# Four of eight experts computed with 96 token slots in two passes of plain float32 in place of 128 slots in a split product

**Trace summary.** How to read it: one execution, slowest core, us unless ns; L and a number is a source line. 1 busy time by engine, 2 the same in 40 slices (tenths; PEclk the granted TensorE clock), 3 DMA queues, 4 the chain that set the end, 5 groups by cost and what they waited for, 6 DMA issues and landing times.

```text
span 1313.0 us, 18084 instructions
## 1 busy us (share of the span) xinstructions
PE 1283.3 (98%) x7215; PEld 981.8 (75%) x7215; DVE 860.4 (66%) x1003; ACT 709.4 (54%) x866; POOL 40.0 (3%) x59
## 2 busy tenths in 40 slices
PE   8999999999999999999999999999999999999897
PEld 8879999989888788733588888874357888887333
DVE  5976554565576799710499989982039998999100
ACT  6455444445435678600478777870047887787100
POOL 5500000010000000000000000000000000000000
PEclk9999999999999999999999999999999999999999
DMA  8398555644325599999999999999999999999897
GB/s 280 120 319 284 178 182 191 193 160 139 119 97 176 209 353 384 338 382 402 408 409 406 405 409 409 402 392 346 402 409 409 407 403 409 409 402 402 315 405 284
DMA packets 149859, 418.49 MB, mean 319 GB/s; under 512 B 9168, under 2 KB 48776, under 8 KB 149768
## 3 DMA queue, kind: packets, MB, share of 16 engines
q1 hardware_dynamic: 149544, 416.72, 84.3%
q10 hardware_dynamic: 224, 0.54, 0.1%
HBM read 416.19 MB, written 1.05 MB: 318 GB/s over the span
## 4 chain that ended last, share of the span: by engine, by line
PE 84%; DVE 6%; DMA 3%; SPq 3%; ACT 2%; issue 1%; DVEq 0%; ACTq 0%
PE bank L978 22%; PE bank L980 21%; PE bank L979 21%; PE bank L1317 10%; PE bank L1410 3%; DMA ring<-in_moe_w_gate 3%; DVE wlo L527 2%; SPq L587 2%; DVE arena L507 1%; PE bank L1348 1%; PE bank L1267 1%; ACT whi L521 1%; PE bank L1440 0%; DMA ring<-in_ev_w_in 0%; PE bank L1276 0%
## 5 line engine op out<-in xcount | busy, mean ns | idle before, releaser
L527 DVE TENSOR_TENSOR wlo<-ring,whi 128x1024 fp32r<-128x1024 f32 x538 | 647.3, 1232 | 133.9 <-ACT whi L521 125.9
L521 ACT ACTIVATE whi<-ring 128x1024 fp32r<-128x1024 f32 x538 | 563.2, 1061 | 181.9 <-PE bank L980 168.9
L978 PE MATMUL bank<-whi,xhi 128*128 128x512 f32 x624 | 248.2, 398 | 4.0 <-DVE wlo L527 3.8
L980 PE MATMUL bank<-whi,xlo 128*128 128x512 f32 x624 | 244.1, 391 | 0.0
L979 PE MATMUL bank<-wlo,xhi 128*128 128x512 f32 x624 | 243.7, 390 | 0.0
L978 PE MATMUL bank<-xhi,whi 128*128 128x256 f32 x608 | 174.1, 286 | 3.7 <-DVE wlo L527 1.7
L979 PE MATMUL bank<-xlo,whi 128*128 128x256 f32 x608 | 172.2, 283 | 0.0
L980 PE MATMUL bank<-xhi,wlo 128*128 128x256 f32 x608 | 172.2, 283 | 0.0
L1317 PE MATMUL bank<-ring,arena 128*64 128x512 f32 (+1 forms) x768 | 150.3, 546 | 3.2 <-issue 3.2
L978 PE MATMUL bank<-whi,hhi 128*128 128x512 f32 x384 | 150.9, 393 | 1.5 <-DVE wlo L527 1.5
L979 PE MATMUL bank<-wlo,hhi 128*128 128x512 f32 x384 | 149.6, 390 | 0.0
(11 more groups left out here) (252 smaller groups left out, 965.3 us busy)
## 6 DMA issues: line engine op xcount, KB each, us to landing
ring<-in_moe_w_gate SPq DMA_DIRECT2D x112, 1024.0 KB, 14.7
ring<-in_moe_w_up SPq DMA_DIRECT2D x112, 1024.0 KB, 14.0
ring<-in_moe_w_down SPq DMA_DIRECT2D x112, 1024.0 KB, 13.9
ring<-in_od_w_in SPq DMA_DIRECT2D x12, 1024.0 KB, 5.2
ring<-in_ffn_w_gate SPq DMA_DIRECT2D x11, 1024.0 KB, 7.8
ring<-in_ffn_w_up SPq DMA_DIRECT2D x11, 1024.0 KB, 6.5
ring<-in_ffn_w_down SPq DMA_DIRECT2D x11, 1024.0 KB, 4.9
ring<-in_ev_w_in SPq DMA_DIRECT2D x6, 1024.0 KB, 9.3
```

The source lines that it names most:

```text
L521: eng.activation(split_half(whi, u, h), raw_half(u, h), ACT.Copy).then_inc(hi_ready, 1)
L527: eng.tensor_tensor(split_half(wlo, u, h), raw_half(u, h), split_half(whi, u, h).bitcast(F32), ALU.subtract).then_inc(lo_ready, 1)
L978: pe.matmul(dst, lhs[0], rhs[0], start=start, stop=False)
L980: return pe.matmul(dst, lhs[1], rhs[0], start=False, stop=stop)
```

**Old kernel.**

| what | value |
|---|---|
| median of 3 runs | 1313.47 us (1311.62 to 1313.82) |
| profiled execution: time, span | 1314.87 us, 1313.0 us |
| TensorE (PE) busy | 1283.3 us, 98% |
| VectorE (DVE) busy | 860.4 us, 66% |
| ScalarE (ACT) busy | 709.4 us, 54% |
| granted TensorE clock, mean | 0.995 |
| HBM read | 416.19 MB, 318 GB/s over the span |

**Reference program.**

```python
def swiglu(h, w_gate, w_up, w_down):
    return (jax.nn.silu(h @ w_gate) * (h @ w_up)) @ w_down

def moe_swiglu(h, router_w, router_b, w_gate, w_up, w_down):
    Bn, S, D = h.shape
    ht = h.reshape(Bn * S, D)
    logits = (ht @ router_w).astype(jnp.float32) + router_b.astype(jnp.float32)
    top_val, top_idx = lax.top_k(logits, TOP_K)
    gates = jax.nn.softmax(top_val, axis=-1)
    combine = jnp.sum(jax.nn.one_hot(top_idx, N_EXPERTS, dtype=jnp.float32) * gates[..., None], axis=1)
    out = jnp.zeros_like(ht)
    for e in range(N_EXPERTS):
        out = out + combine[:, e:e + 1] * swiglu(ht, w_gate[e], w_up[e], w_down[e])
    return out.reshape(Bn, S, D)
```

**Patch.** Four full places become places of a new kind, "three", with 96 slots, 64 and 32: the order is three, half, three, full, half, three, three, half. A three place does not split weights. Each group of units (those of one gate, up or down step, two or four) passes the array twice: the first 64 slots with two column tiles of 64, the other 32 with four column tiles of 32, on different columns of the weights. The order of the two passes is turned from group to group. A buffer is free once the second pass has read it. The scatter adds the two parts in the accumulator. TensorE's branch moves behind the last expert, the further passes become sixteen, and the output is stored in four pieces.

```diff
-KINDS = ("full", "half", "full", "full", "half", "full", "full", "half")
-SLOTS = {"full": 128, "half": 64}
+KINDS = ("three", "half", "three", "full", "half", "three", "three", "half")
+SLOTS = {"full": 128, "three": 96, "half": 64}
...
+        xt = grow[:, 0:DT * SLOTS["three"]].rearrange("p (k n) -> p k n", n=SLOTS["three"])
...
+        act64, act32 = act[:, 0, :], act[:, 1, 0:256]
+        ehid64, ehid32 = ehid[:, 0, :], ehid[:, 1, 0:256]
+        hT64, hT32, y32 = hT[:, 0, :], hT[:, 1, 0:256], hT[:, 1, 256:512]
...
+                        sp.wait_ge(half_read if holder.kind == "half" else three_read, holder.reads(n_))
...
-            splits_to(2 * MOE + 2)
+            splits_to(2 * MOE)
...
+            def gathered_columns(p):
+                for h in range(2):
+                    s.wait_ge(three_gathered, 2 * p.three + h + 1)
+                    s.activation(xt[:, 4 * h:4 * h + 4, :].rearrange("p k n -> p (k n)"),
+                                 bank[(7, 3)[h]][:, 0:4 * SLOTS["three"]], ACT.Copy).then_inc(three_x, 1)
...
+            def gather_columns(p):
+
+                n_ = SLOTS["three"]
+                pe.wait_ge(disp_ready, 2 * p.turn + 2)
+                for h in range(2):
+                    for c in range(4):
+                        for t in range(TT):
+                            d = 4 * h + c
+                            mm = pe.matmul(bank[(7, 3)[h]][:, c * n_:(c + 1) * n_], normed[:, t, d * P:(d + 1) * P],
+                                           disp[:, t, 64:64 + n_], start=(t == 0), stop=(t == TT - 1))
+                    mm.then_inc(three_gathered, 1)
...
+            three_order = [(0, 1)]
+
+            def three_passes(p, units, product, middle=None):
+
+                for n_, part in enumerate(three_order[0]):
+                    if n_ and middle is not None:
+                        middle()
+                    for g, u in enumerate(units):
+                        if n_ == 0:
+                            pe.wait_ge(loaded[(MOE + u) % RING], p.loads(u))
+                        mm = product(part, g, u)
+                        if n_:
+                            mm.then_inc(three_read, 1)
+                three_order[0] = three_order[0][::-1]
+
+            def three_wide(p, at, sc, b, middle=None, taken=False):
+
+                n_, w = wide_units(sc), columns[sc][1]
+                k = DT // n_
+
+                def product(part, g, u):
+                    if taken and part == 0 and (k * g) % 4 == 0:
+                        pe.wait_ge(three_x, 2 * p.three + k * g // 4 + 1)
+                    for r in range(k):
+                        kk = k * g + r
+                        lhs = xt[:, kk, (0, 64)[part]:(64, 96)[part]]
+                        m, c = (64, 32)[part], w // (2, 4)[part]
+                        for q in range((2, 4)[part]):
+                            mm = pe.matmul(bank[b + part][m * q:m * q + m, 0:c], lhs,
+                                           view(MOE + u, k)[:, r, c * q:c * q + c], start=(kk == 0), stop=(kk == DT - 1))
+                    return mm
+
+                three_passes(p, [at[sc] + g for g in range(n_)], product, middle)
...
+            def three_expert(p, after_it):
+
+                def turn_hidden64(sc):
+                    pe.wait_ge(three_hid, 2 * p.step(sc) + 1)
+                    if sc >= 1:
+                        pe.wait_ge(three_hT, 2 * p.step(sc))
+                    for f in range(columns[sc][1] // (2 * P)):
+                        mm = pe.transpose(bank[6][:, f * P:(f + 1) * P], ehid64[:, f * P:(f + 1) * P], ident[:, :])
+                    mm.then_inc(three_hidT, 1)
+
+                def turn_hidden32(sc):
+                    w = columns[sc][1]
+                    at = w // 2 if sc == NS - 1 else 0
+                    pe.wait_ge(three_hid, 2 * p.step(sc) + 2)
+                    if sc < NS - 1:
+                        pe.wait_ge(three_hT, 2 * p.step(sc) + 1)
+                    for f in range(w // (4 * P)):
+                        mm = pe.transpose(bank[6][:, at + f * P:at + (f + 1) * P], ehid32[:, f * P:(f + 1) * P], ident[:, :])
+                    mm.then_inc(three_hidT, 1)
+
+                def down(sc):
+                    w = columns[sc][1]
+
+                    def product(part, g, u):
+                        for k in range(2):
+                            f, n_ = 2 * g + k, w // ((2, 4)[part] * P)
+                            m, c = (64, 32)[part], D // (2, 4)[part]
+                            at = f % n_ * P + m * (f // n_)
+                            for q in range((2, 4)[part]):
+                                mm = pe.matmul(bank[4 + part][m * q:m * q + m, 0:c], (hT64, hT32)[part][:, at:at + m],
+                                               view(MOE + u, 2)[:, k, c * q:c * q + c], start=(sc == 0 and f == 0),
+                                               stop=(sc == NS - 1 and f == w // P - 1))
+                        return mm
+
+                    return [down_at[sc] + g for g in range(w // (2 * P))], product
+
+                three_wide(p, up_at, 0, 2)
+                for sc in range(1, NS):
+                    pe.wait_ge(three_act, 2 * p.step(sc))
+                    three_wide(p, gate_at, sc, 0)
+                    if sc == 1:
+                        pe.wait_ge(three_hid, 2 * p.step(1))
+                        if p.turn:
+                            pe.wait_ge(added, p.turn * 4)
+                        turn_slots(p)
+                    turn_hidden64(sc - 1)
+                    pe.wait_ge(three_hid, 2 * p.step(sc))
+                    three_wide(p, up_at, sc, 2, middle=lambda: turn_hidden32(sc - 1))
+                    if sc == 1:
+                        pe.wait_ge(dispT_ready, 2 * p.turn + 2)
+                    pe.wait_ge(three_hT, 2 * p.step(sc))
+                    three_passes(p, *down(sc - 1))
+                turn_hidden64(NS - 1)
+                turn_hidden32(NS - 1)
+                if after_it is not None:
+                    take(after_it)
+                pe.wait_ge(three_hT, 2 * p.step(NS))
+                half_next = after_it is not None and after_it.kind == "half"
+                three_passes(p, *down(NS - 1), (lambda: turn_rows(after_it)) if half_next else None)
+                if after_it is not None:
+                    first_wide(after_it)
+                pe.wait_ge(three_y, 2 * p.three + 2)
+                for t in range(TT):
+                    for h in range(2):
+                        pe.matmul(bank[4 + 2 * h + t][:, :], dispT32[64 * h:64 * h + 64, t, :], ys[64 * h:64 * h + 64, :],
+                                  start=True, stop=False).then_inc(three_part, 1)
+                for first in range(2):
+                    pe.wait_ge(three_part, 8 * p.three + 4 * first + 4)
+                    for t in range(TT):
+                        for h in range(2):
+                            c = (first + t) % 2
+                            q = 2 * h + c
+                            mm = pe.matmul(bank[4 + 2 * h + t][:, 256 * c:256 * c + 256], dispT4[32 * q:32 * q + 32, t, :],
+                                           y32[32 * q:32 * q + 32, :], start=False, stop=(first == 1))
+                            mm.then_inc(scattered if first else three_part, 1)
+
+            def expert(p, after_it, final=True):
+                {"full": full_expert, "three": three_expert, "half": half_expert}[p.kind](p, after_it)
+
+            for i in range(NE):
+                expert(places[i], places[i + 1] if i + 1 < NE else None)
+
+            def begin(p):
+                pe.wait_ge(added, p.turn * 4)
+                gather(p)
+                first_wide(p)
+
+            more = overflow(pe)
+            with pe.If(more == 1):
+                further(pe, begin, expert)
...
-            for h in range(2):
-                sp.wait_ge(out_ready, 2 * h + 2)
-                sp.dma_start(out[0][:, h * 512:(h + 1) * 512].rearrange("(t p) d -> p t d", p=P),
-                             resid[:, :, h * 512:(h + 1) * 512]).then_inc(out_stored, 16)
-            sp.wait_ge(out_stored, 32)
+            for n_ in range(2 * TT):
+                h, t = n_ // TT, n_ % TT
+                sp.wait_ge(out_ready, n_ + 1)
+                sp.dma_start(out[0][t * P:(t + 1) * P, h * 512:(h + 1) * 512],
+                             resid[:, t, h * 512:(h + 1) * 512]).then_inc(out_stored, 16)
+            sp.wait_ge(out_stored, 16 * 2 * TT)
...
+            def repeated(kind, t, at, base):
+                ins = d.tensor_scalar(disp[:, t, 0:P].rearrange("p (a b) -> p a b", a=2),
+                                      iota[:, base:base + 64].unsqueeze(1).to_broadcast([P, 2, 64]), at, None, ALU.is_equal)
+                if kind == "three":
+                    ins = d.tensor_scalar(disp[:, t, P:2 * P].rearrange("p (a b) -> p a b", a=4),
```

(113 more changed lines are left out.)

130 lines of the change are left out of this document (83 added, 47 removed).

**Outcome.** Run time went down by 0.56%.

The median fell from 1313.12 us to 1305.73 us (six runs each, 1303.36 to 1307.81); the ratio is 0.9944 with an interval of 0.9932 to 0.9955, so 7.4 us faster. I had forecast 1319 us. The time lies inside the stated range of 1299 to 1338 us, but on the side that I gave a chance of 0.32. The profiled execution spans 1303.6 us, at a mean granted clock of 0.998.

The account below looks back on a forecast made before the run. TensorE was taken to bound the kernel in the experts, the weight stream close behind. 1313.5 + 16 - 10 + 6 gave about 1325, lowered to 1319 us for partly overlapping terms; range 1299 to 1338 us.

Parts of the forecast that it names:

- the side that I gave a chance of 0.32: Whole kernel: faster than before, chance 0.32; strongest way there: quarter pass keeps 55 ns, changes of size hidden, about 1298 us.
- the split chain: Between a half expert and the next, and at the first expert: some 2.3 us given back three times.
- 4 us longer: Each three expert against a full one: product 5 us less, added costs about 2, 4 and 3 us; 16 us in all.
- The rate of the new product: Three expert, per unit: 1.76 us for the 64-slot pass and 0.88 us at best for the 32-slot pass, 2.64 us together.
- The old one: Full expert's product: ten units in 27.7 us, so 2.77 us each.
- The costs against it: Three expert: short quarters about 2 us, doubled turning of slots and longer scatter about 4, changes of tile size about 3.
- quarters of 128 columns: Short quarters in four units of a three expert: about 2 us more.
- changes of tile size: Three expert: twelve changes at 0.15 to 0.3 us each, about 3 us more.
- The branch: TensorE's branch: its 3.15 us given back in full, part of the 10 us taken off.
- The stream's cost: Weight loads: first pass takes units at 1.76 us, they land at 2.57; 3 us after two half experts, 6 us added.
- an overlap of the terms: Final sum: the added terms overlap in part, so about 1325 became 1319 us.

**Why the prediction was wrong.**

**The main cause.** The kernel became 7.4 us faster (ratio 0.9944) mainly because its first expert no longer waits for VectorE. With the new kind in the first place alone the ratio was 0.9938, the whole gain; with all places as before and everything else of the change kept it was 0.9997, no gain. Before, VectorE sorted the experts for 3.9 us while TensorE ran through the split halves that it had, stood 2.3 us, and then worked at a mean granted clock of 0.77 for the next 7.4 us. The new kind reads the ring as it is, so nothing waits for the sort. From the start of the first product to the first turning of slots, the first 12 units take 31.5 us (432.4 to 463.9, starts in the timeline) where they took 37.8 (431.6 to 469.4). Of these 6.3 us, 2.7 are waits for low halves (the 2.3 and a shorter one of 0.4), 1.7 the slow clock (0.23 of 7.4 us), and the rest, some 1.9 us, the cheaper product; that split is an estimate from the profiles. A wait of 2.8 us put into the new kernel, with a slow clock behind it, made the first turning 5.0 us later and brought 3.3 us of the gain back. With the first place alone put back to full the ratio was 0.997, as with that wait (0.9969). So in the new kernel the wait costs as much as a full first place, as far as the times can tell. The gain that is left beside it, some 4 us, comes with the three other new places, as the change without new places brought nothing; the two shares do not simply add up, since the first place alone brought as much as all four. The slow clock is not there in each run: with the first place put back to full TensorE stood 2.6 us and the clock stayed at 1.00.

**The first expert was priced at 2.3 us and was worth 5.5 us.** I counted the split chain (ScalarE rounds a half unit, VectorE makes its low half), some 2.3 us each time, at the first expert and after two half experts. At the first expert I saw neither that the sort stood between two splits nor that the clock fell after the wait; my rows all began behind it, at 582 us. After a half expert the chain cost less than priced, as TensorE's wait for it was only 0.6 us: from one turning of slots to the next it is 95.4 us instead of 96.4 the first time, and the second time 95.9 instead of 95.8.

**A three expert was forecast 4 us longer and is 1 us shorter** (122.6 against 123.6 us). This is the term that turned the sign. The rate of the new product was right: four units take 10.46 us, 2.62 us each, where I said 2.64. The old one was read a little high, as the 27.7 us for ten units hold a turning of the hidden tile; without its 0.44 us a unit takes 2.73 and not 2.77 us, so the product gains 4.6 us and not the 5.5 that my two rates give. The costs against it were too high. The groups with quarters of 128 columns take 5.34 us for two units, 2.67 us each, so almost nothing more, where I had put 2 us an expert. The scatter takes 3.5 us instead of 1.9 and the turning of slots 1.3 instead of 0.6, together 2.4 us and not 4. For the changes of tile size I had charged 3 us, at a price that no row of mine gave. Turning the order of the passes leaves one for each group, and a run with one more in each group of four showed 0.15 us for it, the low end of my price; as the 10.46 us of a group already hold its change, nothing is to be added. Some 1 us of the new costs I have not placed.

**The branch was counted in full, and no gain from it is clear of the noise.** I took its 3.15 us off the end. TensorE did reach the last expert 5 us sooner with it gone, as a slow clock followed it (0.91 in the 20 us around it). But in the last expert TensorE then waits for the last loads, and the stretch behind the last scatter is longer. With all places as before and the branch moved, the last turning of slots came 5.1 us sooner and the profiled span was 1.4 us shorter; the ratio was 0.9997 (0.9988 to 1.0006). With the branch alone put back into the new kernel the ratio was 0.9948 against 0.9944.

**The stream's cost was sought in the wrong place.** I charged 6 us for first passes that outrun the loads after half experts, and read a load's 18.08 us in the chain of waits as a sign of it. That is the length of the load; TensorE itself waited 2.8 us for loads in all experts before. In the new kernel it waited 1.2 us for gate units of the new kind and 5.8 us for down units of the half kind, 2.2 of them after 1264 us, at the end of the last expert. Where the stream does cost is the end: from the last turning of slots to the last scatter the new kernel takes 59.3 us, and 56.2 us when only half the bytes of the last expert are loaded, which made the whole 0.9912.

**The sum.** I had also taken 6 us off for an overlap of the terms, without a row for it, and no run shows it. Put the measured 1 us shorter for each three expert into my sum, without that deduction, and it gives 1305.5 us, which is the measured time by luck: the first expert is priced too low in it, and the half experts, the branch and the stream too high.

Put together from the profiles of before and after: TensorE comes to the last turning of slots 14.1 us sooner, 6.6 of them by the second turning, 4.9 from the branch (3.15 us, and 13.9 instead of 15.7 us for the products behind it, which ran slow before), and 2.6 from the other places and the ways into them. Then 3.1 us go to waits for the last loads and 1.6 us to the stretch behind the start of the last scatter (8.8 instead of 7.3 us): 9.4 us in these two profiles, of which the medians show 7.4. It stays open why the three other places bring 0.3% where the first is full and nothing visible where it is new. The profiled spans show 3.1 and 2.1 us for them, and the uncertainty of the times, some 2 us, is as large.

**What to carry to other kernels.**

Ask of each engine that feeds TensorE not only whether its mean rate suffices, but what else it has to do in the stretch: here 3.9 us of small work on an engine with a tenth of slack stopped TensorE at both places where it was put, and the slow clock that mostly followed the stop added to it. A gain on TensorE counts only up to the next place where it meets the stream. In these profiles the time won in the first expert, where the ring is full, reached the end (5.5 us at the first turning, 5.9 us of the span with the new kind there alone), and of the time won by the branch at the front of the last expert, where the ring runs empty, little did (5.1 us at the last turning, 1.4 us of the span).

**What the runs showed of the hardware that was not expected.**

- Four column tiles of 32 side by side keep their rate: the 1536 instructions of 256 columns in the gate and up products took 88.0 us, 57 ns each. Two column tiles of 64 side by side with 512 columns took 7.02 us for 32 instructions, 219 ns each; a quarter of that, for half the columns and twice the tiles, would be 55 ns. With 128 columns, 512 took 15.6 us, 30 ns each, where an eighth would be 27. The rows are of the groups of TensorE by shape in the new kernel (busy us, mean ns, idle):

```profile
L1434 PE MATMUL bank<-ring,arena 128*32 128x256 f32 x1536 | 88.0, 380 | 0.1
...
L1434 PE MATMUL bank<-ring,arena 128*32 128x128 f32 x512 | 15.6, 274 | 0.0
```

- A stand of 2.1 to 2.8 us in the first expert was followed by a fall of the clock in four profiled kernels: before (2.3 us), with all places as before and the rest of the change kept (2.6), with the sort moved (2.1), and with the wait put in (2.8). In a fifth, with the first place alone full again, a stand of 2.6 us was not. In the kernel before and in the one with the sort moved, the products came 0.43 us apart instead of 0.23 for some 3 us, the level of 1.2 instead of 2.4 GHz. The Trainium skill, page "TensorE: Matmul & The Clock Gate", Part 1, says that the clock is gated by how busy the engine was shortly before. The four falls agree with it.
- TensorE's branch cost it 3.15 us in one kernel and 6.36 us in another. At the end of the program it is not free either: from the last addition to the end of the span it was 4.9 us with the branch behind the last expert (1298.66 to 1303.6) and 2.7 us with it ahead (1303.99 to 1306.7), with the same four stores in both, in one profile each.
